# Delta-rule heads of a two-layer transformer: the masked decay matrix is made ahead on GpSimd

### What is the reference?

```python
decay_mat = jnp.where(incl, jnp.exp(jnp.where(incl, diff, 0.0)), 0.0)      # diff: differences of summed log decays
kb = kc * bc[..., None]                                                    # bc: beta, one number for each token
a_mat = jnp.where(strict, jnp.einsum('nbhid,nbhjd->nbhij', kb, kc) * decay_mat, 0.0)
sol = lax.linalg.triangular_solve(a_mat, rhs, left_side=True, lower=True, unit_diagonal=True)
attn_intra = jnp.einsum('nbhid,nbhjd->nbhij', qc, kc) * decay_mat
# a scan over the chunks then carries a 128 x 128 state for each head and direction
```

### What was edited?

GpSimd forms `rate` = `DT` x beta, then times the mask without the diagonal, for each direction, before its two weight splits (that is, while the previous head's scan runs). VectorE forms each `AT` as one product of the gram matrix in PSUM and `rate`; `Gs` is gone. `masked` moves behind the edges and the low squares in GpSimd's order. ScalarE rounds a head's output to its high part (`bh`) in the next head, behind the first two evictions, where it did so at the end of the head that made it; the first loop step is taken out of the loop for that.

```diff
 # GpSimd
+                def rates(b):
+                    f = l * DNH + b
+                    wait(pool, E["at_ready"], 2 * f)
+                    pool.tensor_copy(hbeta[:, :], tab[:, ds(b, 1), 8 * HB_BETA:8 * HB_BETA + 8].rearrange("p a n -> p (a n)")).then_inc(E["rate_ready"], 1)
+                    pool.wait_ge(E["rate_ready"], 5 * f + 1)
+                    for d in range(2):
+                        beta = hbeta[:, 4 * d:4 * d + 4].rearrange("p (c e) -> p c e", e=1).broadcast_to([128, TC, 128])
+                        pool.wait_ge(E["dt_ready"], 2 * f + d + 1)
+                        pool.tensor_tensor(c4d(rate[:, d, :]), c4d(DT[:, d, :]), beta, ALU.mult).then_inc(E["rate_ready"], 1)
+                        pool.wait_ge(E["rate_ready"], 5 * f + 2 * d + 2)
+                        pool.tensor_tensor(c4d(rate[:, d, :]), c4d(rate[:, d, :]), bc(cst[:, C_OFF:C_OFF + 128], TC, 128),
+                                           ALU.mult).then_inc(E["rate_ready"], 1)
...
                     if follow:
-                        masked(o + 1)
                         if not after:
                             split(P[("head", l)][0] + b + 2, 0)
                         edges(b + 1, 2)
                         for n in range(2):
                             low_squares(b + 1, n)
+                        masked(o + 1)
+                        rates(b + 1)
                         split(P[("head", l)][0] + b + 2, 1)
                         split(P[("head", l)][0] + b + 2, 2)
...
                 masked(l * DNH)
+                pool.wait_ge(tab_ready, l + 1)
+                rates(0)
 # ScalarE
-                if output:
-                    have(act, E["on_ready"], o + 1)
-                    act.activation(bh[:, ds(b - 1, 1), c0:T].rearrange("p a t -> p (a t)"), gate[:, c0:T],
-                                   ACT.Copy).then_inc(E["bh_ready"], 1)
+                if output and not front:
+                    output_high(l, b - 1)
...
                         at = 2 * v + d
+                        if pending and at == 1:
+                            output_high(l, b - 2)
...
-                with steps.loop(1, DNH - 1, 3) as b:
+                head(l, 1, True, pending=False)
+                with steps.loop(2, DNH - 1, 3) as b:
                     head(l, b, True)
 # VectorE
                 def low_a(d):
-                    dve.wait_ge(E["dt_ready"], 2 * f + d + 1)
-                    for c in range(TC):
-                        s = slice(128 * c, 128 * c + 128)
-                        last = stt(out=AT[:, d, s], in0=Gs[:, s], scalar=hb[:, hcol(HB_BETA, d, c)], in1=DT[:, d, s],
-                                   op0=ALU.mult, op1=ALU.mult)
-                    last.then_inc(E["at_ready"], 1)
+                    dve.wait_ge(E["rate_ready"], 5 * f + 2 * d + 3)
+                    dve.tensor_tensor(AT[:, d, :], bank[4][:, :], rate[:, d, :], ALU.mult).then_inc(E["at_ready"], 1)
...
                     dve.wait_ge(E["gram"], f + 1)
-                    dve.tensor_tensor(c4d(Gs), c4d(bank[4][:, :]), bc(cst[:, C_OFF:C_OFF + 128], TC, 128), ALU.mult).then_inc(E["gs_ready"], 1)
-                    dve.wait_ge(E["gs_ready"], f + 1)
 # TensorE
-                pe.wait_ge(E["gs_ready"], o + 1)
+                pe.wait_ge(E["at_ready"], 2 * o + 2)
                 level(0, 0)
```

More of the change, by code:

```diff
@@ L177, in build @@
         scr = sb("scr", [128, 6160])
-        scr_r = sb("scr_r", [128, 3, 2 * 512], f32r)
+        scr_r = sb("scr_r", [128, 2, 2 * 512], f32r)
         lmat = sb("lmat", [128, 2, 512])
@@ L183, in build @@
         hgc = sb("hgc", [128, 8])
+        hbeta = sb("head_beta", [128, 8])
+        rate = sb("rate", [128, 2, 512])
         eps = sb("eps", [128, 1])
@@ L220, in build @@
         vtok = s_(4108, 512)
-        Gs = s_(4620, 512)
         KQs = s_(5132, 512)
@@ L287, in build @@
             "l2_sum", "l2_rstd", "kn_ready", "qn_ready", "k_turned", "v_turned", "ktok_ready", "vtok_ready",
-            "gram", "kq_sum", "kq_ready", "gs_ready", "dm_ready", "dt_ready", "eg_ready", "qt_ready", "it_ready",
+            "gram", "kq_sum", "kq_ready", "rate_ready", "dm_ready", "dt_ready", "eg_ready", "qt_ready", "it_ready",
             "at_ready", "atr_ready", "a_turned", "l_ready", "pm_ready", "q_sum", "qi_sum", "qtr_ready",
@@ L950, in output_and_front, with output_high, head @@
                     silu_table()
-                if output:
-                    have(act, E["on_ready"], o + 1)
-                    act.activation(bh[:, ds(b - 1, 1), c0:T].rearrange("p a t -> p (a t)"), gate[:, c0:T],
-                                   ACT.Copy).then_inc(E["bh_ready"], 1)
-            def head(l, b, follow):
+                if output and not front:
+                    output_high(l, b - 1)
+            def output_high(l, h):
+                c0 = CTX if l == DEPTH - 1 else 0
+                have(act, E["on_ready"], l * DNH + h + 1)
+                act.activation(bh[:, ds(h, 1), c0:T].rearrange("p a t -> p (a t)"), gate[:, c0:T],
+                               ACT.Copy).then_inc(E["bh_ready"], 1)
+            def head(l, b, follow, pending=True):
                 c0 = CTX if l == DEPTH - 1 else 0
```

### What does the profiler show before the change?

How to read it: one execution, slowest core, us unless ns; L and a number is a source line. 1 busy time by engine, 2 the same in 40 slices (tenths; PEclk the granted TensorE clock), 3 DMA queues, 4 the chain that set the end, 5 groups by cost and what they waited for, 6 DMA issues and landing times.

```text
span 2966.1 us, 50430 instructions
## 1 busy us (share of the span) xinstructions
PE 2917.7 (98%) x17768; PEld 2448.6 (83%) x17768; DVE 1924.3 (65%) x3475; ACT 1443.7 (49%) x2408; POOL 375.5 (13%) x327
## 2 busy tenths in 40 slices
PE   7999999999999999999999999999999999999998
PEld 5888888888887788888888888888888889799887
DVE  4777767767536734445665766657777766766777
ACT  5222257778546722234222342223677767744654
POOL 0000014545101000000000000000244421000000
PEclk9999999999999999999999999999999999999999
DMA  7544521111221022223444434444221224155454
GB/s 287 191 168 175 182 93 50 64 63 50 79 92 65 23 102 97 99 101 111 173 154 151 175 123 171 163 142 168 87 74 64 70 71 151 43 179 176 167 181 156
DMA packets 101845, 365.63 MB, mean 123 GB/s; under 512 B 11216, under 2 KB 12880, under 8 KB 101584
## 3 DMA queue, kind: packets, MB, share of 16 engines
q1 hardware_dynamic: 98384, 353.02, 33.8%
q10 hardware_dynamic: 3328, 10.81, 1.0%
HBM read 362.67 MB, written 1.11 MB: 123 GB/s over the span
## 4 chain that ended last, share of the span: by engine, by line
PE 89%; DVE 3%; ACT 2%; POOL 2%; issue 2%; DMA 1%; SPq 0%; DVEq 0%; POOLq 0%; ACTq 0%
PE bank L2146 69%; PE bank L2125 4%; PE bank L2127 2%; PE bank L2708 1%; PE bank L2448 1%; PE bank L2490 1%; PE bank L2681 1%; PE bank L2694 1%; PE bank L2423 1%; PE bank L2501 1%; PE bank L2480 1%; PE bank L2420 1%; PE bank L2513 1%; POOL m L500 1%; DVE wlo L1334 1%
## 5 line engine op out<-in xcount | busy, mean ns | idle before, releaser
L605 ACT ACTIVATE whi<-raw 128x1024 fp32r<-128x1024 f32 x518 | 546.6, 1058 | 991.7 <-PE bank L2146 964.3
L2146 PE MATMUL bank<-uh,whi 128*128 128x512 f32 (+1 forms) x2688 | 1000.9, 372 | 6.5 <-DVE m L1917 1.9
L2146 PE MATMUL bank<-ul,whi 128*128 128x512 f32 (+1 forms) x2688 | 979.5, 364 | 0.0
L2146 PE MATMUL bank<-uh,wlo 128*128 128x512 f32 (+1 forms) x2688 | 978.4, 364 | 0.0
L1334 DVE TENSOR_TENSOR wlo<-raw,whi 128x1024 fp32r<-128x1024 f32 x476 | 583.1, 1226 | 368.2 <-ACT whi L605 353.7
L2146 PEld LDWEIGHTS bank<-uh,whi 128*128 128x128 f32 x2688 | 508.1, 189 | 95.1 <-issue 23.0
L2146 PEld LDWEIGHTS bank<-uh,wlo 128*128 128x128 f32 x2688 | 508.2, 189 | 72.0 <-issue 3.4
L2146 PEld LDWEIGHTS bank<-ul,whi 128*128 128x128 f32 x2688 | 508.7, 189 | 70.7 <-issue 4.0
L2146 PE MATMUL bank<-bh,whi 128*128 128x512 f32 (+1 forms) x930 | 340.1, 366 | 0.8 <-DVE bl L2065 0.8
L2146 PE MATMUL bank<-bl,whi 128*128 128x512 f32 (+1 forms) x930 | 337.6, 363 | 0.0
L2146 PE MATMUL bank<-bh,wlo 128*128 128x512 f32 (+1 forms) x930 | 337.6, 363 | 0.0
(11 more groups left out here) (315 smaller groups left out, 3809.8 us busy)
## 6 DMA issues: line engine op xcount, KB each, us to landing
raw<-stream SPq DMA_DIRECT2D x520, 512.0 KB, 3.3
ada_raw<-stream SPq DMA_DIRECT2D x132, 512.0 KB, 4.2
gc_row<-gc_rows ACTq DMA_DIRECT2D x16, 512.0 KB, 3.6
m<-stream SPq DMA_DIRECT2D x5, 512.0 KB, 13.0
h<-h_in SPq DMA_DIRECT2D x1, 2048.0 KB, 11.3
cst<-consts SPq DMA_DIRECT2D x1, 1104.0 KB, 9.0
lmat<-stream SPq DMA_DIRECT2D x2, 512.0 KB, 11.3
gc_row<-stream SPq DMA_DIRECT2D x2, 512.0 KB, 11.8
```

The source lines that it names most:

```text
L605: act.activation(whi[:, j, :], raw[:, j, :], ACT.Copy).then_inc(hi_ready, 1)
L2146: last = mm(bank[j if to is None else to][:, c0:c1], w(t, a), x[:, t, c0:c1], start=n == 0, stop=n == 3 * kts - 1)
```

### What were the times without the change?

| what | value |
| --- | --- |
| median of three runs | 2965.64 us |
| the profiled execution: its time, its span | 2967.92 us, 2966.1 us |
| TensorE busy | 2917.7 us (98%) |
| VectorE busy | 1924.3 us (65%) |
| ScalarE busy | 1443.7 us (49%) |
| GpSimd busy | 375.5 us (13%) |
| granted TensorE clock, mean | 0.999 |
| chain that ended last, by engine | PE 89%, DVE 3%, ACT 2%, POOL 2%, issue 2%, DMA 1% |

### Faster or slower?

The kernel needs nearly the same time, 0.25% more.

The changed kernel takes 2975.03 us (median of 7 runs, 2973.23 to 2978.32) against 2965.78 us (median of 7 runs) for the kernel before on the same chips: a ratio of 1.0025, 95% interval 1.0016 to 1.0035. It is slower, by about 7 us. The profiled execution took 2973.23 us, with a span of 2971.4 us.

A forecast was written before the change was run, and what follows sets the result against it. The prediction took TensorE to bound the kernel where the change acts. A 3 us loss from late GpSimd splits less 2 us of recovered waits gave +1 us, no change: 2966.5 us, between 2962 and 2973.5.

The forecast's parts named there:

- no change likeliest: Whole kernel: terms sum to +1 us; chance of a time within 0.2% 0.70, faster 0.08, slower 0.22.
- TensorE bounds the first layer's heads: First layer's heads: TensorE busy for 43.00 of 43.00 us, so work taken from VectorE or ScalarE gives nothing back.
- at most 4 to 5 us of TensorE's waits could be won: Some seven heads, a little more around the first: upper limit of the gain, about 0.15% of the time.
- some 2 us would be: Second layer: about 0.3 us a head of TensorE's waits may be recovered, 2 us in all.
- VectorE saves some 1.5 us a head: VectorE, each head: masking (0.68 us) removed, eight products (2.19 us) replaced by two of about 0.7 us each.
- its own split, coming a microsecond later, eats most of it: VectorE's split of panel 3 waits for GpSimd's, comes a microsecond later and eats most of VectorE's saving.
- the 0.3 us forecast: Second layer: TensorE's waits that may be recovered in each head, 2 us in all.
- the negative term: Second layer: GpSimd's weight split ends near 2205.2, TensorE needs it at 2204.7; stall about 0.5 us a head, 3 us in all.
- the strongest way to slower: Both layers: GpSimd's late splits, also slowing VectorE's normalisation, hold TensorE 0.5 us in fourteen heads: about 2973 us.

### Why was the prediction right and where it was wrong?

The main cause of the loss is that GpSimd's four products in each head make its weight splits start 1.8 us later, so that the second split (2201.91 + 4.91 = 2206.82) still runs when VectorE begins the next head. VectorE's first instruction there, a copy of 128x48 from SBUF to SBUF, is then held until the split is over: 1.53 us in place of 0.19. The normalised keys come late, and TensorE waits 0.94 us before the gram product, 6.1 us over seven heads of the second layer. With two of the four products taken away again the copy took 0.19 us, the wait was gone and the kernel took 2963.17 us (2967.72 before, on the same chips); with all four added to the kernel before, into a tile that nothing reads, it took 2977.06 us.

The prediction said 2966.5 us, between 2962 and 2973.5, no change likeliest. The median is 2975.03, 1.5 us above that range; the ratio of 1.0025 on the 2965.78 us of before gives 2973.2, just inside. The likeliest case was missed: it is slower by a quarter of a per cent.

- That TensorE bounds the first layer's heads, so that nothing can be gained there: right. A head there took 43.52 us before and 43.64 after, with TensorE busy for all of a stretch of 43 us, although VectorE's copy was held there too (0.97 us in place of 0.19).
- That at most 4 to 5 us of TensorE's waits could be won, and some 2 us would be, by VectorE's saving and by an earlier start of ScalarE's evictions: the moves gave nearly all of it. With the two moves alone (GpSimd's masks after its low squares, ScalarE's rounding of a head's output in the next head) a head of the second layer took 37.91 us instead of 38.14, 0.23 us against the 0.3 us forecast; with two products on GpSimd besides, which shorten VectorE's work from 2.19 to 1.29 us, it took 37.88. In the total time of the kernel with the moves alone this gain lies within the uncertainty (ratio 0.9986 to 1.0005).
- That VectorE saves some 1.5 us a head, and that its own split, coming a microsecond later, eats most of it: right in size (0.68 + 2.19 against 1.28; the split starts at 2207.71 instead of 2206.60), for another reason. The split did not wait for GpSimd's; the copy before it was held.
- The step that failed is the negative term, "a stall of about 0.5 us a head", put on the weight panel that TensorE takes from GpSimd's first late split. That stall did not come. The forecast had GpSimd's four products start at 2197.2 and end at 2202.7, where its own terms, 2197.2 and four times 1.31, give 2202.4. They started at 2197.18, those with beta took 1.04 us and not 1.31, and the split began at 2201.91. Half of 4.91 later the panel was ready (about 2204.4, an estimate), and TensorE began it at 2204.48 without a wait, with 0.1 us to spare. The loss came one split later, as the hold on VectorE, at 0.94 us a head, twice the term. The 3 us that the forecast put on it in all thus stood for a stall that did not occur.
- The prediction did name late splits that "also slow VectorE's normalisation beside them", but only as the strongest way to slower, at 2973 us. The rows that price it lay in the trace before: GpSimd's splits ended at 2205.05 us and VectorE's copy began at 2205.54. The forecast's own times had the first late split end near 2205.2; half of 4.92 later the second ends, near 2207.7, two microseconds after that copy began before. A spare of 0.5 us against work of 4.7 us put in front of it, of which a wait for ScalarE that was there before absorbed 2.9 us, should have made it the likeliest case in the second layer. The 2973 us put on it agree with the measured time partly by chance: they were 0.5 us in fourteen heads of both layers, and the loss was about 0.9 us in seven heads of one.

The loss by stretch agrees with this. Between VectorE's first instructions of the second and the last head of the second layer 228.84 us became 234.49; behind the latter 569.87 became 570.70, with the last of the seven waits. The same stretch of the first layer grew by 0.72 us and its first head by 0.58, and the first head of the second layer shrank by 0.28. That is 7.5 us in all, against about 7.4 by the ratio. The two profiled spans differ by less, 5.3 us: the stretch ahead of the first head was 3.73 us shorter after, and that between the two layers' heads 1.53 us longer. Each of these holds a dip of the granted clock to 0.91 in one of the two profiles (420 to 440 us before, 2100 to 2120 us after). What makes the rest of that difference no run here shows.

### What carries over to other kernels?

An engine that is busy for 13% of the span is not free at every moment: ask when its last instruction ends, and which instruction of VectorE with operands in SBUF starts next to it. Where TensorE has nothing left to do but wait for VectorE, as in the second layer here, work moved to GpSimd has to end before VectorE's critical reads of SBUF begin; the room for it is the gap between the two in the trace (0.5 us here, beside the time GpSimd waited for another engine), not its idle share. Where TensorE had other work, in the first layer, the copy was held for 0.8 us, and a head took 43.64 us, against 43.52 before and 43.45 with the two moves alone. When a small copy has grown by a microsecond in the profile, look for the GpSimd instruction that ends with it.

### What did the runs show of the hardware?

A held instruction shows as busy, not as waiting: the copy's 1.53 us count as VectorE's work, and no idle time before it names GpSimd. Which engine is held depends on who begins first. In the first layer before, VectorE's split came first and GpSimd's subtraction of the output's squares took 1.70 us, longer than the 1.32 it took when it came first. GpSimd's and VectorE's timelines before:

```profile
617.13 1.70 POOL L537 TENSOR_TENSOR bl<-m,bh 128x512 fp32r<-128x512 f32 x1 [2.82 <-ACT m L932]
...
616.48 1.22 DVE L1334 TENSOR_TENSOR wlo<-raw,whi 128x1024 fp32r<-128x1024 f32 x1
```

After, GpSimd came first by 0.1 us, and it was VectorE's split that took longer, 2.29 us instead of 1.22:

```profile
614.36 1.32 POOL L552 TENSOR_TENSOR bl<-m,bh 128x512 fp32r<-128x512 f32 x1 [1.06 <-ACT m L950]
...
614.47 2.29 DVE L1360 TENSOR_TENSOR wlo<-raw,whi 128x1024 fp32r<-128x1024 f32 x1
```

The scan's steps on VectorE, which read a PSUM bank beside SBUF, were not held. During the splits of the second layer after the change (2201.91 to 2206.82) a pair of them kept its 0.61 us, which it also took at 2196.90, with GpSimd idle:

```profile
2202.05 0.61 DVE L1855 SCALAR_TENSOR_TENSOR scr<-scr,hb,bank 128x128 f32<-128x128 f32 x2 [0.32 <-PE bank L2521]
2203.41 0.61 DVE L1838 SCALAR_TENSOR_TENSOR scr<-bank,hb,scr 128x128 f32<-128x128 f32 x2 [0.74 <-PE bank L2500]
```

The Trainium skill, page "SBUF — State Buffer", section "Who interferes with whom", says that GpSimd shares one pair of SBUF ports with VectorE, that copies in a two-port mode and instructions with two SBUF inputs contend for it, the latter with GpSimd instructions that read SBUF, and that the one to issue first keeps it for the whole instruction while the other blocks fully. The traces here agree: the copy ended at 2206.86 with the split at 2206.82, and the key product, when it was first, took 2.02 us in place of 0.68. In which mode the copy ran no run here shows.

GpSimd's product with beta, which reads one number for 128 elements, took 1.04 us where its product with a full mask took 1.29.
